# Attention value products in steps of two key blocks with four places for transposed probabilities, and rotary partner rows made by ScalarE copies and VectorE shuffles

**Profiler page.** One profiled execution on the slowest core, in us unless ns is written; L12 is line 12 of the kernel. 1 busy time (PEld: TensorE's weight loads), 2 busy tenths in 40 slices (PEclk: granted clock), 3 DMA queues, 4 the chain that ended last, 5 costly groups with the idle time before them and its releaser, 6 DMA issues.

```text
span 4213.7 us, 40412 instructions
## 1 busy us (share of the span) xinstructions
PE 3945.9 (94%) x13224; PEld 2024.8 (48%) x13224; DVE 2656.3 (63%) x4869; ACT 1088.6 (26%) x2166; POOL 804.4 (19%) x1089
## 2 busy tenths in 40 slices
PE   8978898999989999999989999899989889999997
PEld 3643343444444444444444444344434447777775
DVE  6785868879764358897785449999788421321313
ACT  1124102212134123212155122212125541220211
POOL 5440005555000000000000009997000000000000
PEclk9969999999999999999999999999999999999999
DMA  4352124444221211122211212111220093112221
GB/s 146 121 141 71 60 70 138 139 148 151 93 101 41 70 60 67 61 77 75 71 57 36 70 60 80 48 68 67 78 69 9 1 268 112 60 64 71 70 80 52
DMA packets 157636, 349.76 MB, mean 83 GB/s; under 512 B 21488, under 2 KB 103920, under 8 KB 135824
## 3 DMA queue, kind: packets, MB, share of 16 engines
q1 hardware_dynamic: 124112, 274.74, 19.7%
q0 software_dynamic: 33344, 72.68, 6.0%
HBM read 334.33 MB, written 55.16 MB: 92 GB/s over the span
## 4 chain that ended last, share of the span: by engine, by line
PE 75%; DVE 18%; ACT 3%; issue 2%; DMA 1%; SPq 0%; POOL 0%; DVEq 0%; ACTq 0%; POOLq 0%
PE ps L1042 31%; PE ps L1040 16%; PE ps L1055 12%; DVE t_t L2186 6%; PE ps L1219 3%; PE ps L1259 3%; PE ps L1270 3%; PE ps L1103 2%; DVE arena L2454 1%; DVE arena L2141 1%; PE ps L1406 1%; DVE threshold_tried L2190 1%; PE ps L1079 1%; DVE arena L2243 1%; ACT arena L1659 1%
## 5 line engine op out<-in xcount | busy, mean ns | idle before, releaser
L1042 PE MATMUL ps<-arena,weight_ring 128*128 128x512 f32 x3936 | 1719.1, 597 | 13.4 <-DVE arena L1998 8.9
L1042 PEld LDWEIGHTS ps<-arena,weight_ring 128*128 128x128 f32 x3936 | 750.0, 191 | 973.2 <-issue 961.7
L2186 DVE TENSOR_SCALAR_CACHE_REDUCE t_t<-arena,threshold_tried 128x384 bf16<-128x384 f32 (+13 forms) x448 | 661.9, 1477 | 10.9
L1040 PE MATMUL ps<-arena,weight_ring 128*128 128x288 f32 x2592 | 635.9, 408 | 9.8 <-DVE arena L1998 9.2
L1040 PEld LDWEIGHTS ps<-arena,weight_ring 128*128 128x128 f32 x2592 | 495.2, 191 | 148.2 <-issue 10.8
L1055 PE MATMUL ps<-arena,weight_ring 128*128 128x512 f32 (+1 forms) x1360 | 522.0, 546 | 4.1 <-DVE arena L2076 3.5
L2454 DVE SCALAR_TENSOR_TENSOR arena<-arena,ffn_conv_w 128x512 f32<-128x512 f32 x352 | 281.2, 800 | 340.7 <-ACT ffn_carry L1919 245.8
L1055 PEld LDWEIGHTS ps<-arena,weight_ring 128*128 128x128 f32 x1360 | 253.4, 207 | 265.1 <-issue 259.7
L1903 ACT COPY arena<-ffn_carry 128x2 f32<-128x2 f32 x176 | 34.0, 193 | 1177.6 <-PE ps L1042 816.4
L2425 DVE TENSOR_TENSOR arena<-arena,ps 128x512 f32<-128x512 f32 (+1 forms) x96 | 67.4, 702 | 299.8 <-PE ps L1040 190.7
L982 POOL DMA_DIRECT2D out_y<-arena x3 | 2.7, 896 | 1290.3 <-DVE arena L1998 1129.6
(11 more groups left out here) (229 smaller groups left out, 3654.2 us busy)
## 6 DMA issues: line engine op xcount, KB each, us to landing
weight_ring<-in_w_pairs SPq DMA_DIRECT2D x165, 1024.0 KB, 4.9
weight_ring<-in_w_down SPq DMA_DIRECT2D x64, 704.0 KB, 4.1
gathered_k<-in_k_t POOLq DMA_DIRECT2D x256, 64.0 KB, 2.2
gathered_v<-in_v_t POOLq DMA_DIRECT2D x256, 64.0 KB, 2.2
arena<-gathered_k SPq DMA_DIRECT2D x64, 256.0 KB, 5.5
arena<-gathered_v SPq DMA_DIRECT2D x64, 256.0 KB, 3.3
arena<-in_x_t SPq DMA_DIRECT2D x8, 1024.0 KB, 9.1
gathered_idx<-in_idx_t POOLq DMA_DIRECT2D x256, 32.0 KB, 2.0
```

The source lines that it names most:

```text
L1040: ins = mm(bank[:, half, :], w, src[:, half, :], start=start, stop=stop)
L1042: ins = mm(bank, w, src, start=start, stop=stop)
L2186: step(W.tensor_scalar(junk, S, TRY[:, :].bitcast(F32), 0.0, ALU.is_ge, ALU.add, accum_out=COUNT[:, :]))
```

**Old kernel.**

| what | value |
|---|---|
| time, median of 3 runs (lowest to highest) | 4215.19 us (4214.88 to 4216.58) |
| profiled execution, time / span | 4215.26 us / 4213.7 us |
| TensorE matmuls busy | 3945.9 us, 94% |
| VectorE / ScalarE / GpSimd busy | 2656.3 us, 63% / 1088.6 us, 26% / 804.4 us, 19% |
| chain of waits that ended last, by engine | PE 75%, DVE 18%, ACT 3%, issue 2% |
| PE idle at value products (L1270), until the copy L1786 | 19.5 us, 30 times, longest 1.2 us |
| PE idle at index logits (L1103), until the ReLU L1659 | 53.6 us, longest 13.8 us |
| input projection of tile 3 and around it, 2330 to 2530 us | PE 197.68 us busy, DVE 86.14, ACT 32.79 |
| attention of tile 3, 3160 to 3372 us | PE 188.37 us busy, DVE 135.28, ACT 116.72; granted clock 0.97 |

**Computes.**

```python
def rope(x, pos):                       # x1 and x2 are partners: rows d and d + half of a head
    ...
    x1, x2 = xf[..., :half], xf[..., half:]
    return jnp.concatenate([x1 * cos - x2 * sin, x2 * cos + x1 * sin], axis=-1)

# project(): 8 query heads and 2 key heads of 64 rows, all turned (half = 32);
# 8 indexer heads and 1 indexer key of 64 rows, the first 32 turned (half = 16)
q = rope(q.reshape(B, T, N_HEADS, HEAD_DIM), pos)
k = rope(k.reshape(B, T, N_KV_HEADS, HEAD_DIM), pos)
qi = partial_rope(qi.reshape(B, T, IDX_HEADS, IDX_DIM), pos)
ki = partial_rope(layernorm(ki, g_ik, b_ik)[:, :, None, :], pos)[:, :, 0]

# dsa_attend(): each query keeps its 256 best causal keys by the indexer's score
s = jnp.einsum('btkgd,btjkd->btkgj', qg, ks) * (HEAD_DIM ** -0.5)
pr = jax.nn.softmax(s, axis=-1)
o = jnp.einsum('btkgj,btjkd->btkgd', pr, vs)
```

**Modification.**

`values` takes two key blocks at a time: two groups of transposes ahead, then the score matmuls of two steps, then the value products of both blocks. `PT` moves from the two-place `SQ` into the four places of `QI`. `steps` gives twice the score units per step and places the exponentials by steps of two.

The permutation matmuls of the rotary parts are gone. For `k` and `q`, four ScalarE instructions of 32 partitions each read the projection's PSUM bank and write the partner rows to the auxiliary bank (`partner`). For `qi` and `ki`, VectorE makes them by a `stream_shuffle` of `RAW` within each 32 partitions. The two "mean64" matmuls of the indexer key stay (`key_mean`).

```diff
@@ -39,6 +39,7 @@
 NEG = -1e30
 IN_PAIRS = 9
 OUT_PAIRS = KT_D // 2
+HALF_TURN = [(r + 16) % 32 for r in range(32)]
 UP_PAIRS = FT
 DOWN_HALVES = 2 * KT_D
 GATE_PAIRS = KT_D // 2
@@ -139,13 +140,13 @@
 def steps(nk, nxt):

     if nxt is None:
-        return 1, []
+        return 2, []
     blk, jj = nxt
-    per = -(-2 * blk.nch // nk)
+    per = 2 * -(-2 * blk.nch // nk)
     exps = []
     for x in range(2):
         last = ((x + 1) * blk.nch - 1) // per
-        exps += [(min(last + 2 + m, nk - 1), 2 * jj + x, m) for m in range(2)]
+        exps += [(min(last + 2 + m, (nk - 1) // 2), 2 * jj + x, m) for m in range(2)]
     return per, exps


@@ -298,7 +299,6 @@
         SG = RAW

         DG = RAW[:].rearrange("p x n -> p (x n)").rearrange("p (s j n) -> p s j n", s=2, j=4)
-        PT = SQ
         CAR = sb("ffn_carry", [P, 2 * FT, 2])
         WI = sb("idx_head_w", [P, SEQ // P, HEADS])
         WIS = sb("idx_head_w_sample", [P, HEADS])
@@ -351,6 +351,7 @@
         XC = XN
         Q = view(10240, [4, TILE])
         QI = view(12288, [4, TILE])
+        PT = QI
         SC = view(14336, [SEQ])
         NF = [view(16384 + 1024 * i, [SEQ], BF16) for i in range(4)]
         R = view(20480, [2, 2, TILE])
@@ -475,7 +476,8 @@
         xn3_full = sem("normed_gate_input_ready")
         h_add = sem("residual_added")
         raw_full = sem("raw_ready")
-        aux_full = sem("aux_ready")
+        aux_full = sem("idx_key_mean_ready")
+        turned = sem("partner_rows_ready")
         aux_free = sem("aux_bank_free")
         cen_full = sem("idx_key_centred")
         var_in = sem("idx_key_squared")
...
@@ -1072,12 +1074,11 @@
                     ins = product(t, bank, w[:, m, k, :], t.xn(k), k == 0, k == KT_D - 1)
                 ins.then_inc(mm_done, 1)

-            def to_aux(t, ready, matrix, src):
-
-                pe.wait_ge(ready, n.next(ready))
-                pe.wait_ge(aux_free, n.next(aux_free))
-                mm(AUXB[aux[0] % 2][:, 0:t.n], mat[matrix], src, start=True, stop=True).then_inc(aux_full, 1)
-                aux[0] += 1
+            def key_mean(t, ready, value, bank, src):
+
+                pe.wait_ge(ready, value)
+                pe.wait_ge(aux_free, 7 * t.q + 3 - bank)
+                mm(AUXB[bank][:, 0:t.n], mat["mean64"], src, start=True, stop=True).then_inc(aux_full, 1)

             def unit_bank(kind, count):

@@ -1125,6 +1126,11 @@
                         if j >= 2:

                             pe.wait_ge(glu_done, 4 * t.q + j - 1)
+                        elif t.sample:
+                            pe.wait_ge(turned, 5 * t.q)
+                        elif not t.glu_first:
+
+                            pe.wait_ge(turned, 5 * t.q + 3 + 2 * j)
                         s = weights()
                         for m in range(2):
                             bank = banks[(j if t.glu_first else j + 1) % 2][m]
@@ -1155,27 +1161,21 @@
                 if t.sample:

                     pe.wait_ge(l_read, blocks[4].logit0)
-                to_aux(t, raw_full, "swap64", RAW[:, 0, 0:t.n])
-                to_aux(t, raw_full, "mean64", RAW[:, 1, 0:t.n])
+                key_mean(t, raw_full, 10 * t.q + 2, 1, RAW[:, 1, 0:t.n])
                 for p in range(1, 5):
                     s = weights()
                     if p == 1 and t.glu_first:
                         pe.wait_ge(glu_done, 4 * t.q + 4)
+                    if p == 2:
+                        pe.wait_ge(turned, 5 * t.q + 1)
+                    elif p > 2:
+
+                        pe.wait_ge(raw_full, 10 * t.q + 2 * p - 2)
                     group(t, banks[p % 2][0], s, 0, t.x1)
                     if p == 1:
-                        to_aux(t, var_in, "mean64", T3[:, 0:t.n])
+                        key_mean(t, var_in, t.q + 1, 0, T3[:, 0:t.n])
                     group(t, banks[p % 2][1], s, 1, t.x1)
-                    if p == 1:
-                        to_aux(t, kin_full, "swap32", RAW[:, 1, 0:t.n])
-                    else:
-                        for m in range(2):
-                            to_aux(t, raw_full, "swap32" if p <= 3 else "swap64", RAW[:, m, 0:t.n])
-                half = t.blocks // 2
-                for b in range(half):
-                    token_block(b)
-                for m in range(2):
-                    to_aux(t, raw_full, "swap64", RAW[:, m, 0:t.n])
-                for b in range(half, t.blocks):
+                for b in range(t.blocks):
                     token_block(b)
                 if not t.glu_first:
                     glu_pairs()
@@ -1261,16 +1261,20 @@
                     ins.then_inc(t_full, 1)

                 turn(0)
-                for kc in range(nk):
-                    turn(kc + 1)
-                    for what in todo[per * kc:per * kc + per]:
+                turn(1)
+                for two in range(0, nk, 2):
+                    for kc in range(two + 2, min(two + 4, nk + 1)):
+                        turn(kc)
+                    for what in todo[per * two // 2:per * two // 2 + per]:
                         unit(*what)
-                    pe.wait_ge(t_copied, k0 + kc + 1)
-                    for kv in range(2):
-                        ins = mm(PP[2 + jj][64 * kv:64 * kv + 64, 0:2 * P],
-                                 V[:, kc, 64 * kv:64 * kv + 64], PT[:, (p0 + kc) % 2, kv * 2 * P:(kv + 1) * 2 * P],
-                                 start=kc == 0, stop=kc == nk - 1)
-                    ins.then_inc(t_used, 1)
+                    for kc in range(two, min(two + 2, nk)):
+                        pe.wait_ge(t_copied, k0 + kc + 1)
+                        for kv in range(2):
+                            ins = mm(PP[2 + jj][64 * kv:64 * kv + 64, 0:2 * P],
+                                     V[:, kc, 64 * kv:64 * kv + 64],
+                                     PT[:, (p0 + kc) % 4, kv * 2 * P:(kv + 1) * 2 * P],
+                                     start=kc == 0, stop=kc == nk - 1)
+                        ins.then_inc(t_used, 1)

             def conv_variance(t):
                 sum_squares(t, "mean512", t.var_bank, 4)
@@ -1680,24 +1684,37 @@

                 if t.glu_first:
                     glu_pairs()
+                def partner(src, use, scale):
+
+                    if t.sample and use == 0:
+                        ac.wait_ge(l_read, blocks[4].logit0)
+                    ac.wait_ge(aux_free, 7 * q + max(use + 1, 2))
+                    for r in range(0, P, 32):
+                        ins = A.mul(AUXB[use % 2][r:r + 32, 0:w], src[r ^ 32:(r ^ 32) + 32, :], scale)
+                    ins.then_inc(turned, 1)
+
                 for m in range(2):
                     ac.wait_ge(mm_done, base + 1 + m)
                     if t.glu_first:
                         ac.wait_ge(glu_done, 4 * q + 3 + m)
                     A.copy(RAW[:, m, 0:w], PP[m][:, 0:w]).then_inc(raw_full, 1)
+                    if m == 0:
+                        partner(PP[0][:, 0:w], 0, 1.0)

                 ac.wait_ge(cen_full, q + 1)
                 A.activation(T3[:, 0:w], RAW[:, 1, 0:w], ACT.Square).then_inc(var_in, 1)

-                ac.wait_ge(aux_full, 12 * q + 3)
+                ac.wait_ge(aux_full, 2 * q + 2)
                 std(RS[:, 0, 0:w], AUXB[0][:, 0:w], 1.0, std_a)
                 for p in range(1, 5):
                     for m in range(2):
                         ac.wait_ge(mm_done, base + 2 * p + m + 1)

                         ac.wait_ge(rope_done, 10 * q + 2 * p + m - 1)
-                        A.mul(RAW[:, m, 0:w], PP[2 * (p % 2) + m][:, 0:w], 1.0 if p <= 2 else 0.125)\
-                            .then_inc(raw_full, 1)
+                        src, scale = PP[2 * (p % 2) + m][:, 0:w], 1.0 if p <= 2 else 0.125
+                        A.mul(RAW[:, m, 0:w], src, scale).then_inc(raw_full, 1)
+                        if p > 2:
+                            partner(src, 2 * p + m - 3, scale)
                 def token_block(b):
                     toks[0] += 1
                     ac.wait_ge(tok_full, toks[0])
@@ -1780,12 +1797,12 @@
                 for kc in range(blk.nk):
                     k, p = k0 + kc, p0 + kc
                     ac.wait_ge(t_full, k + 1)
-                    if p >= 2:
-
-                        ac.wait_ge(t_used, p - 1)
-                    A.copy(PT[:, p % 2, :], PP[k % 2][:, :]).then_inc(t_copied, 1)
+                    if p >= 4:
+
+                        ac.wait_ge(t_used, p - 3)
+                    A.copy(PT[:, p % 4, :], PP[k % 2][:, :]).then_inc(t_copied, 1)
                     for at, j, m in exps:
-                        if at == kc:
+                        if 2 * at == kc - 1 or kc == blk.nk - 1 and 2 * at == kc:
                             exp(units[i + 1][0], j, m)

                 k = k0 + blk.nk
...
@@ -2035,24 +2052,27 @@
                 ve.wait_ge(std_b, 3 * t.g + 3)
                 normalise(t.rs(), t.h, t.h, 3, y_full)

-            def next_aux():
```

(48 more changed lines are left out.)

**Estimate beforehand.** TensorE was taken to bound both changed places, input projection and attention. The terms 30 + 25 + 12 - 18 gave 49 us, of which 47 were taken: 4168 us, between 4138 and 4194.

**Outcome.** The edit saved 1.0% of the run time.

The changed kernel took 4170.85 us (median of 4 runs, 4169.18 to 4172.1) against 4215.03 us of the kernel before in the same job: a ratio of 0.9895, with a 95% interval of 0.9878 to 0.9912. It is 44.2 us faster; 4168 was predicted.

What follows compares the result with a forecast made beforehand.

Steps and rivals of the forecast that it cites:

- switches between kinds of matmul: Attention: steps of two key blocks save one 0.15 us switch per block, 272 blocks, 41 us, of which 25 us counted.
- deeper buffer: Attention: removes most of TensorE's 19.5 us of waits for copied probabilities, counted as 12 us.
- late exponentials: Attention: exponentials come two to four key blocks later, so TensorE's 51 us of waits between units grow by 18 us.
- the rounding to 47: Whole kernel: the terms sum to 49 us, of which the prediction took 47.
- Ten matmuls of 0.86 us per prompt tile: Input projection: removing the partner-row matmuls saves TensorE 40 x 0.86 = 34 us; with the sample's, 30 us counted.
- a loss to VectorE's taps: Input projection, first tile: VectorE's convolution taps may take some of the gain, so 30 us was counted.
- idle time there: Input projection: partner copies go to ScalarE and shuffles to VectorE, both said to have idle time; no size given.
- The sample's ten narrow matmuls: Input projection of the sample group: removing its ten narrow partner-row matmuls saves about 2 us.
- The strongest way to slower: Attention: both last exponentials bare at all 28 unit boundaries, 101 us against 34, ending near 4282 us; slower: chance 0.05.

**Why the prediction was right, and where its terms were not.**

The kernel took 4170.85 us against 4168 predicted. The main cause was the expected one: the permutation matmuls are gone from TensorE. With the rotary part alone the kernel took 4181.24 us against 4213.49, 32.3 us less. With the steps of two key blocks alone it took 4202.70 us, 10.8 less. The prediction had 30 for the first and 17 to 19 for the second: 25 for switches between kinds of matmul, 12 for a deeper buffer, less 18 for late exponentials, and 2 less in the rounding to 47. The forecast time was right in part by luck, because terms that were too large and terms that were too small cancelled.

**Ten matmuls of 0.86 us per prompt tile, 34 us, of which 30 are kept.** The size of the sum was right, its make-up was not. Tile 0 gave 8.4 of its 8.6 us, although a loss to VectorE's taps was feared there. Tiles 1 to 3 gave 4.2, 3.9 and 3.1 instead of 8.6 each. There the new partner copies, 2.29 us on ScalarE, stand before the copy that the next TensorE instruction needs. TensorE waits 4.2 us instead of 1.3 and then works for some us at a lower clock. With the partner copies moved behind that copy the kernel took 4158.61 us, 12.2 less (10.6 when each kernel is counted from the kernel before that ran beside it), and the three tiles gave 8.1 us each. In tile 3 the wait became 2.4 us shorter and the eight weight matmuls behind it 1.7 us faster. The prediction's "idle time there" was true of ScalarE's average, not of that moment.

**The sample's ten narrow matmuls, about 2 us.** This was the worst estimate: the stretch became 14.2 us shorter. The ten matmuls took 5.7 us by the starts of the rows around them, at a granted clock of 0.50, and 7.8 us lie ahead of the first of them. The first two rows of PE in the kernel before show a pair of them, 0.85 us from its start to the next; the third stands in the index logits ahead of them:

```profile
219.71 1.06 PE L1079 MATMUL ps<-raw,const_mats 128*128 128x64 f32 x4
220.56 7.03 PE L1055 MATMUL ps<-arena,weight_ring 128*128 128x64 f32 x32
...
183.68 3.57 PE L1055 MATMUL ps<-arena,weight_ring 128*128 128x64 f32 x16 [3.51 <-DVE arena L2076]
```

There TensorE waited 3.51 us for VectorE, and the granted clock from 171 to 204 us was 0.85. After the change the wait is absent and the clock of that stretch is 1.00. VectorE had waited 23.0 us for permutation matmuls in the two first projections, up to 7.3 us at a time, which it now spends on its taps. That this is why it comes in time is read from the trace and was not tested by itself. The gains of tiles 1 to 3, smaller than counted, and that of the sample, larger, cancelled in the sum.

**A switch between kinds of matmul costs 0.15 us, 41 us over 272 key blocks, 25 kept.** The price was right: two key blocks take 2.04 us instead of 2.34. By tile, 0.15 us for each key block is 17.4 us in tile 3 (116 blocks) and 7.8 in tile 1 (52); TensorE's busy time fell by 18.3 and by 1.0, the latter at a granted clock of 0.89 instead of 0.96. In all of attention it fell by 30.5 us, but TensorE's idle time rose by 24.7. What was kept is the 10.8 us that the kernel gained with the steps of two alone, not 25 or the net 17 to 19. Over the span the waits for exponentials rose by 23.6 us and those for masks by 6.1, while those for copies fell. The attention of tile 3 gained 15.5 us and that of tile 1 lost 7.5.

**The deeper buffer removes most of 19.5 us of waits for copies, 12 us.** The waits of the value products did go, to 3.9 us, but not by the buffer: with four places and steps of one block the kernel took 4181.63 us, against 4181.24 with two, and 19.5 us of waits stayed. What held the copies back was the exponentials ahead of them in ScalarE's queue: with these cut to 128 columns, steps of one and two places, 0.7 us of the waits was left. The steps of two take most of them away by leaving more time for each copy, which is read from their order; whether two places would do there was not run.

**Late exponentials cost 18 us more.** In the trace TensorE waits 23.6 us more for them. But with each exponential one step earlier, those waits fell by 17.6 us and the waits for copies rose by 17.2, at 4170.04 us; ScalarE then sat 163.1 us in front of exponentials whose maxima VectorE had not delivered, against 59.6. With exponentials cut to 128 columns the steps of two were worth 15.5 us, against 10.4 with full ones. So the place and the length of the exponentials are not the cause of most of what was given back. What is left is the loop over four kinds of work on three engines, VectorE's maxima among them, and the lower clock after its waits (0.96 to 0.89 in tile 1). How it divides between the masks, the copies and the clock was not separated and stays open.

**The strongest way to slower,** two bare exponentials at each of 28 boundaries, 101 us, did not come: 27 such waits have 74.6 us in all, 23.6 more than before.

**What to carry to other kernels.**

Work that is moved off the busiest engine still has a place in another engine's queue. Look at which instruction stands next there and who waits for it: 2.3 us of copies in the wrong place, once per tile, cost 11 to 12 us. The rotary part brought 32.3 with them there.

Grouping alike matmuls saves a fixed price per switch, which can be read from a long and a short row of the same kind. How much of it is kept depends on who else is on the path: here 30.5 us less of busy time became 11 us of time, and the attention of tile 1, where TensorE waits for exponentials seven times in eight units, became longer.

A wait table that shows a new wait does not show what its removal would bring: moving the exponentials only renamed 17 us of it. Ask next what that engine was itself waiting for.

**What the runs showed of the hardware.**

- After a wait of 4.2 us TensorE's granted clock was 0.75 for the next 10.4 us, and eight weight matmuls took 8.54 us instead of 6.87. After a wait of 1.7 us in the same place it stayed at 1.00. So the longer wait cost more than its length.
- Four ScalarE copies of 32 partitions and 512 columns from PSUM to PSUM took 2.29 us, and one copy of 128 partitions and 512 columns 0.59: a copy of a quarter of the partitions takes nearly as long.
- A `stream_shuffle` of 128x512 float32 took 0.72 us on VectorE, about as long as a `tensor_tensor` of that size (0.69). The Trainium skill, "VectorE: DVE Perf Modes", section "Rules for kernel authors", gives about 2.4 us for 2048 columns of 32 partitions whatever the permutation. A quarter of that would be 0.6 us, an estimate from that page; the trace's 0.72 is 0.12 above it.
